# Gaps between the operand buffers of a two-layer decoder trunk, so that each starts at its own remainder modulo 512 bytes

## The edit

Before w_hi the position in SBUF is noted, and filler tiles are allocated ahead of xa_hi, xa_lo, oT_hi, oT_lo, pT_hi, pT_lo and the arena, so that each of them starts at the given remainder (64, 128, 256, 384, 448, 448, 288), counted from w_hi, modulo 512. The instructions, their order and their shapes stay as they are. w_raw, w_hi and w_lo stay where they were. h and emb, which follow oT_lo, move with it, and sig and the small tiles move with pT_lo.

```diff
         w_raw = sb("w_raw", [P, RAW, PIECE * COL], F32)
+        operand0 = nc.sbuf_base
+
+        def off_line(name, step):
+            pad = (operand0 + step - nc.sbuf_base) % 512
+            if pad:
+                sb(name, [P, pad // 4], F32)
+
         w_hi = sb("w_hi", [P, RING, UNIT * COL], F32R)
         w_lo = sb("w_lo", [P, RING, UNIT * COL], F32R)
+        off_line("xa_hi_pad", 64)
         xa_hi = sb("xa_hi", [P, KD, SEQ], F32R)
+        off_line("xa_lo_pad", 128)
         xa_lo = sb("xa_lo", [P, KD, SEQ], F32R)
+        off_line("oT_hi_pad", 256)
         oT_hi = sb("oT_hi", [P, KG, SEQ], F32R)
+        off_line("oT_lo_pad", 384)
         oT_lo = sb("oT_lo", [P, KG, SEQ], F32R)
         h = sb("h", [P, TT, D], F32)
         emb = sb("emb", [P, TT, D], F32)
+        off_line("pT_hi_pad", 448)
         pT_hi = sb("pT_hi", [P, 2, KP, SEQ], F32R)
+        off_line("pT_lo_pad", 448)
         pT_lo = sb("pT_lo", [P, 2, KP, SEQ], F32R)
...
         ARENA_KB = 48
+        off_line("arena_pad", 288)
         arena0 = nc.sbuf_base
         sb("arena", [P, ARENA_KB * 256], F32)
```

## What the kernel has to compute

```python
def reference(x, p, ...):
    h = x
    for i in range(DEPTH):
        j = i // N_MIXERS
        if i % N_MIXERS == 0:
            h = h + retention_branch(rms_norm(h, ret_norm[j]), ret_w_in[j], ret_w_out[j])
        else:
            h = h + pool_branch(rms_norm(h, pool_norm[j]), pool_w_in[j], pool_w_group[j],
                                pool_scale[j], pool_w_out[j])
        gate = jax.nn.sigmoid(rms_norm(h, ple_norm[i]) @ ple_w_gate[i])
        h = h + gate * (p[i] @ ple_w_proj[i])
    return rms_norm(h, final_norm)
```

## Baseline

| | |
|---|---|
| median of 3 runs | 1616.88 us |
| span of the profiled execution | 1614.2 us |
| PE busy | 1592.1 us (99%), 7240 matmuls |
| PEld (weight load) busy | 1317.2 us (82%) |
| VectorE (DVE) busy | 988.7 us (61%) |
| ScalarE (ACT) busy | 726.6 us (45%) |
| HBM read | 296.60 MB, 185 GB/s over the span |
| granted TensorE clock, mean | 0.998 |

### One profiled run, no edit

How to read it: one execution, slowest core, us unless ns; L and a number is a source line. 1 busy time by engine, 2 the same in 40 slices (tenths; PEclk the granted TensorE clock), 3 DMA queues, 4 the chain that set the end, 5 groups by cost and what they waited for, 6 DMA issues and landing times.

```text
span 1614.2 us, 19583 instructions
## 1 busy us (share of the span) xinstructions
PE 1592.1 (99%) x7240; PEld 1317.2 (82%) x7240; DVE 988.7 (61%) x1218; ACT 726.6 (45%) x888; POOL 5.1 (0%) x13
## 2 busy tenths in 40 slices
PE   7999999999999999999999999999999999999997
PEld 6888888888888888888888888888888888888885
DVE  5676666657566666657656565645565565555665
ACT  6444434344444434345645444344434443445543
POOL 0000000000000000000000000000000000000000
PEclk9999999999999999999999999999999999999999
DMA  9545554545545455545455445555554555555451
GB/s 354 177 166 180 186 197 168 195 163 193 182 171 182 182 185 178 194 181 204 160 179 209 183 183 180 185 182 191 184 186 170 206 182 182 198 192 186 179 188 73
DMA packets 42806, 299.24 MB, mean 185 GB/s; under 512 B 4848, under 2 KB 4864, under 8 KB 7312
## 3 DMA queue, kind: packets, MB, share of 16 engines
q1 hardware_dynamic: 41408, 292.60, 50.5%
q0 software_dynamic: 1072, 5.06, 0.8%
q10 hardware_dynamic: 288, 1.05, 0.2%
HBM read 296.60 MB, written 2.10 MB: 185 GB/s over the span
## 4 chain that ended last, share of the span: by engine, by line
PE 98%; DVE 1%; DMA 1%; ACT 0%; issue 0%; SPq 0%; ACTq 0%
PE accB L303 11%; PE accB L304 11%; PE accB L305 11%; PE accC L303 10%; PE accC L304 10%; PE accC L305 10%; PE accA L303 10%; PE accA L305 10%; PE accA L304 10%; PE side L326 2%; DMA h<-in_x_dram 1%; PE side L368 0%; PE side L366 0%; PE side L367 0%; PE side L415 0%; PE side L416 0%
## 5 line engine op out<-in xcount | busy, mean ns | idle before, releaser
L799 DVE TENSOR_TENSOR w_lo<-w_raw,w_hi 128x1024 fp32r<-128x1024 f32 x552 | 669.7, 1223 | 424.4 <-ACT w_hi L566 420.0
L566 ACT CAST w_hi<-w_raw 128x1024 fp32r<-128x1024 f32 x552 | 579.3, 1054 | 628.0 <-PE accB L305 266.7
L303 PE MATMUL accA<-w_hi,xa_hi 128*128 128x512 f32 x512 | 201.2, 393 | 0.9 <-DVE w_lo L799 0.9
L305 PE MATMUL accA<-w_hi,xa_lo 128*128 128x512 f32 x512 | 199.7, 390 | 0.0
L304 PE MATMUL accA<-w_lo,xa_hi 128*128 128x512 f32 x512 | 199.7, 390 | 0.0
L303 PE MATMUL accC<-w_hi,xa_hi 128*128 128x512 f32 x384 | 150.7, 392 | 0.0
L304 PE MATMUL accC<-w_lo,xa_hi 128*128 128x512 f32 x384 | 149.6, 390 | 0.0
L305 PE MATMUL accC<-w_hi,xa_lo 128*128 128x512 f32 x384 | 149.5, 389 | 0.0
L304 PE MATMUL accB<-w_lo,xa_hi 128*128 128x512 f32 x384 | 149.4, 389 | 0.0
L303 PE MATMUL accB<-w_hi,xa_hi 128*128 128x512 f32 x384 | 149.4, 389 | 0.0
L305 PE MATMUL accB<-w_hi,xa_lo 128*128 128x512 f32 x384 | 149.4, 389 | 0.0
(11 more groups left out here) (183 smaller groups left out, 2120.3 us busy)
## 6 DMA issues: line engine op xcount, KB each, us to landing
w_raw<-in_stream_dram SPq DMA_DIRECT2D x275, 1024.0 KB, 4.8
h<-in_x_dram SPq DMA_DIRECT2D x4, 512.0 KB, 9.8
w_raw<-in_stream_dram SPq DMA_DIRECT2D x2, 512.0 KB, 7.2
dec<-in_decay_dram POOLq DMA_DIRECT2D x1, 1024.0 KB, 8.7
fgain<-in_final_gain_dram POOLq DMA_DIRECT2D x1, 1024.0 KB, 5.1
out_dram<-emb ACTq DMA_DIRECT2D x2, 512.0 KB, 3.1
out_dram<-emb SPq DMA_DIRECT2D x2, 512.0 KB, 2.6
bnd_raw<-in_band_dram POOLq DMA_DIRECT2D x1, 768.0 KB, 7.8
```

Source lines behind the costliest of these rows:

```text
L303: pe.matmul(acc[pair][t][:], xh, wh, start=first and b == 0, stop=False)
L305: mm = pe.matmul(acc[pair][t][:], xl, wh, start=False, stop=last and b == UNIT - 1)
L566: act.copy(w_hi[:, r % RING, :], w_raw[:, r // 2, (r % 2) * 1024:(r % 2 + 1) * 1024]).then_inc(hi_ready, 1)
L799: dve.tensor_tensor(w_lo[:, r % RING, :], w_raw[:, r // 2, (r % 2) * 1024:(r % 2 + 1) * 1024], w_hi[:, r % RING, :].bitcast(F32), ALU.subt ...
```

## Forecast, written ahead of the run

The prediction took TensorE's matmul chain (98%) as the bound: 5472 newly shifted matmuls at 6.9 ns add 37.8 us to 1617 us, nothing removed, giving 1654 us, range 1631 to 1661.

## Timing with the edit

New time over old: 1.0139, so slower.

The changed kernel takes 1639.2 us (1638.68 to 1639.77) beside 1616.87 us for the kernel before on the same chip: ratio 1.0139, 95% interval 1.0124 to 1.0153, or 22.3 us slower.

The account below looks back on a forecast made before the run.

Parts of the forecast that it names:

- only the spacing of the matmuls can move the time: TensorE chain: its matmuls are 98% of it, so the change acts only through how fast one matmul follows another.
- the arena's tiles were slow because of their address and not because of their stage: xb and dT matmuls: arena remainder 320 explains 0.2333 us against 0.2264; dT, used between xa stretches, is slow too.
- The rival, traffic in those stages: Arena stretches: traffic, not address, lengthens spacing; shifted operands keep 0.2264 us, kernel stays at 1617 us; within 0.2%: chance 0.11.
- a stationary tile pays when it doesn't start at a multiple of 512 bytes: Every TensorE matmul: a 512-byte stationary tile not starting at a multiple of 512 costs 6.9 ns.
- all 5472 newly shifted matmuls pay 6.9 ns, 37.8 us: Matmuls on xa, oT and pT: 456 units of 12 newly pay 6.9 ns each, 37.8 us on the chain.
- the two stretches that gave 6.9 ns: Trace before the change: 22 matmuls on oT or xa at 0.2264 us each, 21 on xb at 0.2333 us.
- 128, 256 and 384 might be free and 64 not, 17.7 us as the low case: Shifted tiles: only the 2560 matmuls on xa_hi, at 64, pay; 17.7 us, setting the range's low end.
- moving the arena from 320 to 288 adds little: Arena matmuls on xb and dT: already off remainder 0, they stay off; the move adds a few us or nothing.

## Looking back

### Why the prediction was right in its direction and its loss too large

The main cause: the kernel is a chain of TensorE matmuls, each of which starts 226.7 to 227 ns after the last where the stationary tile (activations) and the moving tile (weights) start at the same place modulo 256 bytes (are in line, for short), and later where they do not. Before, xa, oT and pT were in line with w_hi; the change moved them out of line. xa went from 227.2 to 231.3 ns and oT from 227.0 to 231.3; over all their matmuls the start-to-start distances grew by 17.0 and 6.6 us, of 23.8 us between the two spans and 22.3 us between the medians. With xa alone put back in line the kernel took 1623.66 us, and with all of them 256 bytes off, where they are in line again, 1616.58 us, the time of the kernel before (1616.84 beside it).

- **That only the spacing of the matmuls can move the time: right.** TensorE is 98% of the chain in both traces, VectorE and ScalarE work as before and only wait longer.
- **That the arena's tiles were slow because of their address and not because of their stage: right.** The kernel before with the arena alone moved in line by a filler of 192 bytes took 1608.44 us against 1616.93, and its xb matmuls went from 0.2333 to 0.2267 us. The rival, traffic in those stages, falls with it: a stream of matmuls with everything else idle shows the same spacings.
- **That a stationary tile pays when it doesn't start at a multiple of 512 bytes: wrong as a rule.** It was taken from two points, remainder 0 and remainder 320, which many rules fit. With every buffer moved by 64 bytes together the kernel took 1616.51 us, and in a stream of matmuls alone all eight addresses of the moving tile tried, 64 bytes apart, gave the same spacings at the same distance, within 0.7 ns. So no absolute address counts, only the distance between the stationary and the moving tile. With 256 bytes between them it took 1616.58 us, so the distance counts modulo 256: oT_hi, put at 256, is still in line.
- **That all 5472 newly shifted matmuls pay 6.9 ns, 37.8 us: the mis-sized term.** They paid 4.1 ns on xa and 4.3 on oT, 23.8 us in all. A small part is the reading: the two stretches that gave 6.9 ns have 226.7 and 233.3, 6.6 ns apart, when their starts are not rounded to 0.01 us. The main part is which distances the change chose. A uniform shift of hi and lo does pay nearly the predicted price: with all of them 64 bytes off the kernel took 1651.03 us, 34.2 us more. The change used different distances for hi and for lo, and such a pair has a spacing of its own: 231.2 ns for hi/lo at 64/128 and 231.0 at 256/384 in the stream alone, where 64 alone has 233.4 and 256 alone 226.7. For xa the pair is cheaper than its parts, for oT dearer (the weighted mean of 226.7 and 232.4 would be 228.6).
- **That 128, 256 and 384 might be free and 64 not, 17.7 us as the low case: wrong in two of the three.** In the stream alone a distance of 128, and so 384, has 232.4 ns; only 256 is free. The measured 22.3 us lies nearer to this low case than to the forecast, and it is luck that the range reached down to it: no part of the sum stood for a pair of distances with a price of its own.
- **That moving the arena from 320 to 288 adds little: right.** xb and dT kept 233.3 ns (269.3 and 269.2 us in sum): both distances, 64 and 32 modulo 256, have 233.4 in the stream.

Two rules of the Trainium skill bear on this. Its page "TensorE: Matmul & The Clock Gate", section "Step-by-step: what each phase is for", says that the next tile's weight load takes no SBUF read bandwidth from the running matmul, since the two have read ports of their own. If the two reads did not disturb each other at all, all distances would have one spacing; the stream measured alone has 226.7 to 234.3 ns by distance, so for these fp32r matmuls the rule does not hold as a statement on time. Whether it is bandwidth that is lost there, no run shows. The same page, section "Back-to-back issue gap", says that the spacing is set by load and matmul together; with that the traces agree, as nearly every recorded weight load starts 1 to 5 ns after the matmul ahead of it, and its place relative to the moving tile changes the spacing.

### What to carry to other kernels

Where TensorE is the chain and every matmul has a new stationary tile, compare start-to-start distances of the same matmul by the name of its stationary tile: two buffers that differ by 3% point to their places in SBUF. Lay stationary and moving fp32r operands at the same remainder modulo 256, the arena included: giving each buffer a remainder of its own costs time, and here 192 bytes ahead of the arena gave back 8.5 us. Two values of a remainder show that it matters but not by what rule; before pricing a layout, measure where the pattern repeats, and what a mix of two distances does.

### What the runs showed of the hardware that was not expected

- The spacing of 128x512 fp32r matmuls with a new 128x128 stationary tile each, hi and lo alike, depends on the distance between the two operands' start addresses modulo 256: 226.7 ns at 0, 228.8 at 192, 232.4 at 128, 233.2 to 234.3 at 32, 64, 96, 160 and 224, at a granted clock of 0.996 in the mean (1.0 is 2.4 GHz).
- The recorded weight load does not show it: 188 ns in the mean both before and in the stream over all distances. The distance between starts shows it in full, the recorded length of the matmul in part (oT_lo went from 390 to 397 ns with the change).
- The order matters too: hi at 256 and lo at 384 from the moving tile has 231.0 ns, hi at 384 and lo at 256 has 233.3.
- The price is that of a long run. In the kernel before, the xa matmuls in line with the weights behind a block of transposes have some five to ten spacings of 224 to 236 ns and then settle at 226 to 227; that lifts their mean to 227.2. Nine matmuls in a row on two arena tiles that are in line with each other took 231.0 ns in the mean while the arena was 64 bytes off the weights (modulo 256), and 226.7 with the arena in line.
- In all kernels w_hi and w_lo lie at one remainder. So the runs do not tell whether the stationary tile has to be in line with its own moving tile or with that of the matmul before, during which it is loaded.
- It was not tried which reads in SBUF meet, whether another element size or another shape has the same step, or why the order counts: the runs show the rule, not the circuit behind it.
